# Attention scheduled only among the down-projection's matmuls, SiLU from its own activation table, and layer norms as two VectorE instructions

## The chip, the cores and the metric

One Trainium2 chip, 8 cores. Each core computes one of the 8 batch entries with the same program; no data passes between cores. The metric is the device time in microseconds of the slowest core. The text uses the profile's names: PE is TensorE, DVE VectorE, ACT ScalarE, POOL GpSimd, SP SyncE.

## The reference

One encoder layer on 4096 tokens of width 1024 with 16 meta tokens put ahead of them. Cut to what matters here:

```python
h = layer_norm(concat(meta, x), ln_in_g, ln_in_b)
z = h @ w_in                                   # pooled part, c_q, c_kv, k_rope, gate logits
y_pool = multiscale_pool(v_pool) @ p_pool      # trailing means over 2, 4, 8, 16 tokens
y_mla = attention(rms_norm(c_q), rms_norm(c_kv), k_rope) @ p_mla   # 8 heads, causal by chunks of 64
g = sigmoid(g_logit + b_gate)
h = layer_norm(ALPHA * h + (g[0] * y_pool + g[1] * y_mla) @ w_out, ln1_g, ln1_b)
a = h @ w_up                                   # 1024 -> 2 * 2816
c = a[t-2] * w0 + a[t-1] * w1 + a[t] * w2 + b  # per channel
f = (silu(c_gate) * c_up) @ w_down             # 2816 -> 1024
out = layer_norm(ALPHA * h + f, ln2_g, ln2_b)[16:]
```

## The kernel before, in words

The tokens go in tiles: tile -1 is the 16 meta tokens, tiles 0 to 7 (`NT` = 8) have T = 512 tokens in 4 slabs of 128 rows, slab `s` in `htm[s]`. Tile -1 and tile 0 pass through the mixer first, while POOL has all 58 weight units read in f32 and written to memory in bf16 (`cast_weights`, L1078). We call this the prelude. Then comes, for each tile `i`:

- `front1(i+1)`: the transposed input of tile i+1 and its input projection; then the transposes of tile i's normed rows (`hbn`, 4 slabs) and `mean_squares`.
- `period(i)`: the feed-forward part of tile i, with the attention of tile i+1 laid among its matmuls. `stage_order(i, NT)` (L130 and on) writes this order out as a list of tokens; PE, ACT and DVE all walk the same list and each issues its own share of a token. The dense tokens are the 352 matmuls of the up-projection (22 column blocks `jc`, two branches, 8 steps each) and 176 of the down-projection (2 halves, 22 steps `kc`, 4 slabs). An attention item is one block of 128 keys for one head, a ("score", k) and two items later its ("value", k) (`AHEAD` = 2). A weight says how much of the attention goes ahead of each dense token: 0 for the first 64 and the last 8, 1.0 in the up-projection, 3.5 in the down-projection. By that about a third of the items lie among the up-projection's matmuls. `front2` of tile i+1 (queries, keys, values) stands at token 32, the pooling `windows`, and the input norm of tile i+2 (`xstat`, `xnorm`, `xcast`) at tokens 360 and on.
- `merge(i+1)`: gates, the two branches and the output projection, on PE some 190 matmuls in 8 rounds `m` and then 64; meanwhile DVE does the last layer norm of tile i, slab `m` in round `m`.

Tile j's attention has for each head one item of meta keys, 4j of past keys, and 4 of its own keys, the last four 512, 384, 256 and 128 queries wide. So its share grows from tile to tile. For each item PE does the score into PSUM bank 2 or 3 (L417), ACT the exponential into one of three `pt` buffers (L664, and a small clearing at L668 for own keys), PE the value product into bank 0 or 1, one for each parity of the head (L435). At a head's end DVE does `head_end`: a reciprocal (L903) and a product (L906). The past keys and values come through two slots `kslots`, each loaded by SP when the unit in it is used up (L1232, L1234). Dense groups take PSUM banks 4 to 7 in a period and 2 to 7 elsewhere (`banks.span`).

The convolution and gate of one `jc`: ACT writes the last tap of each branch from PSUM (`convolve`, L709), DVE adds the two others (L966, L969) and the two columns carried over from the tile before (L973), for each branch. SiLU is a tanh on ACT (`half_gate`, L715) and DVE's (tanh + 1) * c (L979); a last product by the up branch (L985) goes to `arena`. The result is twice the true one, so the residual is scaled by 2 * ALPHA (L1002) and the epsilon of the norm is 4 * EPS.

A layer norm: DVE's `statistics` (L785 to L788), POOL's `inverse_deviation` (L1084, L1087), DVE's `normalize` (L793), and then the scale by g and the shift by b: for the input norm and the last norm these are two POOL sums over 128x1024 (`scale_shift`, L1093, L1096), after which POOL issues the store; for the middle norm DVE makes both (L947, L950) and writes `hbn`, and POOL later adds b to `htm` for the residual (`mixer_shift`, L1132). POOL's queue in order, in `gpsimd_program`: the four `mixer_shift`, the input norms of tile i+2, then for each slab `output_norm` with its store and `load_residual` of the slab before, which waits for that store.

In the last tile nothing is laid among the matmuls. The down-projection ends with the 4 slabs of half 1 together, and then come the four statistics, the four norms and the stores.

SP loads six 512 KB tables of g and b (`lnbc`) before any weight.

## Time and profile before

| | us |
|---|---|
| median of 3 runs | 3128.47 |
| lowest and highest | 3120.13, 3184.61 |
| the profiled execution | 3117.89 |
| its spans, core by core | 3096.2 to 3116.3 |
| span of the core shown (core 3) | 3116.3 |
| prelude, to the first up-projection | 481.3 |
| seven periods with attention | 1739.4 |
| seven merges with `front1` | 688.8 |
| last period, without attention | 160.6 |
| from its last matmul to the end | 46.2 |

The rows are of the slowest core of one profiled execution. "Busy" counts time in which the engine has an instruction, and of two that overlap the time once. In a timeline a row may stand for several instructions in a row ("x12"), and the bracket at its end tells how long the engine was idle before it and what ended that. The granted clock is a share of 2.4 GHz; between the two levels it is a mean over the stretch. A row of the windows view has the stretch and its length, then for PE, PEld, DVE, ACT and POOL the busy time and (x) the instructions, the granted clock, the share of the DMA engines in use, and GB/s. A row of waits has who waited for whom, the sum, how many times, and the longest.

### The profile page before, as it was taken

The page shows a single profiled execution, that of the slowest core. Times are in us where ns is not written, and L with a number is a line of the kernel's source. Part 1 is how long each engine was busy: PE and PEld are TensorE (multiplying, and loading weights), DVE is VectorE, ACT ScalarE, POOL GpSimd, SP SyncE. Part 2 cuts the span into 40 slices and gives each one's busy share as a digit, 9 for nine tenths or more (in the row PEclk, how much of TensorE's full clock was granted, in tenths as well). Part 3 has the DMA queues.
Part 4 walks back from the last instruction along what each step waited for, and adds up shares of the span by engine and source line. Part 5 has one row for each costly group of instructions (what it writes and reads, how often), then busy time and mean ns, then how long its engine had stood idle before and what let it go on. Part 6 is the DMA issues. An engine that isn't in the chain of part 4 may idle for free.

```text
span 3116.3 us, 43294 instructions; the slowest of 8 cores (3096.2 to 3116.3 us)
## 1 busy us (share of the span) xinstructions
PE 2391.5 (77%) x11008; PEld 1011.5 (32%) x11008; DVE 1920.5 (62%) x2804; ACT 1440.0 (46%) x2911; POOL 628.0 (20%) x652
## 2 busy tenths in 40 slices
PE   0054468778877888798888988888898889898663
PEld 0021124333332333333333333333333334333221
DVE  1125337876787568756776578646775468524871
ACT  0024215532554346543666266753777348782230
POOL 2202201144004400332013400422012300103013
PEclk9996689989998999989999999999999999999897
DMA  8999873345333543444445433454444444344221
GB/s 161 147 213 174 134 161 104 115 130 192 122 100 113 173 152 117 119 146 165 131 110 164 174 125 111 136 164 147 137 118 136 151 150 126 108 109 158 92 85 57
DMA packets 131833, 422.77 MB, mean 136 GB/s; under 512 B 16000, under 2 KB 23424, under 8 KB 130736
## 3 DMA queue, kind: packets, MB, share of 16 engines
q1 hardware_dynamic: 103904, 303.87, 32.2%
q0 software_dynamic: 20320, 94.94, 14.4%
q10 hardware_dynamic: 7376, 21.19, 2.4%
q8 instruction: 105, 1.72, 0.2%
q14 instruction: 128, 1.05, 0.1%
HBM read 401.43 MB, written 77.92 MB: 154 GB/s over the span
## 4 chain that ended last, share of the span: by engine, by line
PE 35%; DVE 28%; DMA 12%; issue 11%; POOL 8%; ACT 4%; DVEq 1%; another core or an unknown queue 0%; SPq 0%; ACTq 0%; POOLq 0%
PE ps L307 11%; PE ps L515 7%; DVE sb_cv L969 7%; DVE sb_cv L966 7%; PE ps L417 5%; PE ps L435 5%; DMA sb_wslot<-wtb 4%; PE ps L499 4%; DVE sb_rec L903 3%; DVE sb_cv L979 3%; POOL sb_htm L1096 2%; POOL sb_htm L1093 2%; PE ps L475 2%; DMA sb_kslot<-kvv 2%; DMA sb_xr<-x 2%
## 5 line engine op out<-in xcount | busy, mean ns | idle before, releaser
L499 PE MATMUL ps<-sb_hTh,sb_wslot 128*128 128x512 bf16 x2816 | 775.4, 392 | 73.7 <-DVE sb_cv L969 57.4
L664 ACT ACTIVATE sb_pt<-ps 128x512 bf16<-128x512 f32 (+5 forms) x1224 | 676.4, 560 | 311.5 <-PE ps L417 275.5
L515 PE MATMUL ps<-sb_wslot,sb_arena 128*128 128x512 bf16 x1408 | 493.3, 391 | 82.1 <-DVE sb_htm L1002 50.7
L307 PE MATMUL ps<-sb_hTx,sb_wslot 128*128 128x512 bf16 (+2 forms) x1872 | 427.2, 379 | 121.7 <-DMA sb_wslot<-wtb 92.8
L499 PEld LDWEIGHTS ps<-sb_hTh,sb_wslot 128*128 128x128 bf16 x2816 | 271.6, 100 | 430.9 <-issue 160.9
L709 ACT ACTIVATE sb_cv<-ps,sb_consts 128x512 f32<-128x512 f32 x352 | 274.6, 780 | 277.0 <-DVE sb_arena L985 233.2
L417 PE MATMUL ps<-sb_qa,sb_kslot 96*128 96x512 bf16 x896 | 349.6, 390 | 63.0 <-ACT sb_pt L664 42.7
L435 PE MATMUL ps<-sb_pt,sb_kslot 128*128 128x512 bf16 x896 | 349.6, 390 | 0.0
L903 DVE RECIPROCAL sb_rec<-ps 64x512 f32<-64x512 f32 (+1 forms) x72 | 217.0, 3014 | 181.5 <-PE ps L435 178.4
L966 DVE SCALAR_TENSOR_TENSOR sb_cv<-ps,sb_consts,sb_cv 128x511 f32<-128x511 f32 x352 | 262.6, 746 | 78.0 <-ACT sb_cv L709 77.2
L307 PEld LDWEIGHTS ps<-sb_hTx,sb_wslot 128*128 128x128 bf16 (+1 forms) x1872 | 177.1, 104 | 349.9 <-issue 183.2
L969 DVE SCALAR_TENSOR_TENSOR sb_cv<-ps,sb_consts,sb_cv 128x510 f32<-128x510 f32 x352 | 263.4, 748 | 37.4 <-DVE sb_cv L966 0.9
L686 ACT ACTIVATE sb_cv<-ps,sb_consts 128x512 f32<-128x512 f32 (+1 forms) x144 | 92.3, 642 | 379.2 <-PE ps L307 371.1
L515 PEld LDWEIGHTS ps<-sb_wslot,sb_arena 128*128 128x128 bf16 x1408 | 138.5, 100 | 232.5 <-issue 123.6
L1084 POOL TENSOR_SCALAR sb_stat<-sb_stat 128x1 f32<-128x1 f32 (+1 forms) x98 | 25.5, 260 | 841.0 <-DVE sb_stat L788 806.8
L1144 POOL TENSOR_TENSOR sb_hadd<-sb_halo,sb_consts 128x2 f32<-128x2 f32 (+1 forms) x29 | 11.1, 384 | 842.1 <-DVE sb_cv L973 713.0
L307 PE MATMUL ps<-sb_cn,sb_wslot 128*128 128x512 bf16 (+1 forms) x288 | 81.6, 429 | 112.1 <-DVE sb_arena L852 34.5
L417 PEld LDWEIGHTS ps<-sb_qa,sb_kslot 96*128 96x128 bf16 x896 | 88.2, 98 | 227.6 <-issue 168.6
L985 DVE TENSOR_TENSOR sb_arena<-sb_cv 128x512 bf16<-128x512 f32 x176 | 122.4, 695 | 31.6 <-DVE sb_cv L979 31.6
L475 PE MATMUL ps<-sb_wslot,sb_arena 128*128 128x512 bf16 (+1 forms) x528 | 118.6, 383 | 5.1 <-DMA sb_wslot<-wtb 3.3
L979 DVE SCALAR_TENSOR_TENSOR sb_cv<-sb_cv 128x512 f32<-128x512 f32 x176 | 121.8, 692 | 0.9 <-issue 0.6
L435 PEld LDWEIGHTS ps<-sb_pt,sb_kslot 128*128 128x128 bf16 x896 | 89.2, 100 | 101.3 <-issue 12.5
(107 smaller groups left out, 2831.8 us busy)
## 6 DMA issues: line engine op xcount, KB each, us to landing
sb_wslot<-wtb SPq DMA_DIRECT2D x454, 512.0 KB, 4.2
wtb<-wts POOLq DMA_DIRECT2D x54, 512.0 KB, 29.3
sb_kslot<-kvv SPq DMA_DIRECT2D x96, 256.0 KB, 4.8
sb_kslot<-kvk SPq DMA_DIRECT2D x96, 192.0 KB, 3.6
sb_xr<-x ACTq DMA_DIRECT2D x32, 512.0 KB, 6.1
res<-sb_xr POOLq DMA_DIRECT2D x32, 512.0 KB, 4.9
sb_htm<-res POOLq DMA_DIRECT2D x32, 512.0 KB, 7.0
out<-sb_htm POOLq DMA_DIRECT2D x32, 512.0 KB, 4.4
```

The source lines that it names most:

```text
L307: ins = pe.matmul(ps[b][0:lhsT(i).shape[1], 0:Tt], lhsT=lhsT(i), rhs=rhs(i), start=i == 0, stop=i == n - 1)
L417: pe.matmul(ps[b][0:M, n0:Tt], lhsT=K, rhs=qa[0:96, h * T + n0:h * T + Tt], start=True, stop=True).then_inc(*S.up("pe_scored", ("s", j, k)))
L435: pe.matmul(ps[o][:, n0:Tt], lhsT=V, rhs=pt[k % NP][0:M, n0:Tt], start=first, stop=last).then_inc(*S.up("pe_valued", ("pv", j, k)))
L475: ins = pe.matmul(ps[b][0:R, :], lhsT=arena[:, (8 + kc) * T + s * 128:(8 + kc) * T + s * 128 + R], rhs=wo[kc // 4][:, (kc % 4) * 512:(kc % ...
L499: ins = pe.matmul(ps[b][:, :], lhsT=wu[:, kc * 256 + br * 128:kc * 256 + (br + 1) * 128], rhs=hTh[:, kc * T:(kc + 1) * T], start=kc == 0, ...
L515: ins = pe.matmul(ps[b][:, :], lhsT=arena[:, kc * T + s * 128:kc * T + (s + 1) * 128], rhs=wd[:, (kc % 4) * 512:(kc % 4 + 1) * 512], start ...
L664: act.activation(out=p[0:M, n0:Tt], in_=ps[2 + k % 2][0:M, n0:Tt], func=AF.Exp, scale=ATTN_SCALE).then_inc(*S.up("act_exped", sig))
L709: act.activation(out=c[:, 0:T], in_=p[:, :], func=AF.Identity, bias=cst(C_CB + ch), scale=cst(C_CW + 88 + ch)).then_inc(*S.up("act_conv", ...
L903: dve.reciprocal(out=rec[0:64, 0:Tt], in_=o[64:128, 0:Tt]).then_inc(*S.up("dve_attn", ("rec", j, h)))
L966: dve.scalar_tensor_tensor(out=c[:, 1:T], in0=p[:, 0:T - 1], scalar=cst(C_CW + 44 + ch), in1=c[:, 1:T], op0=ALU.mult, op1=ALU.add).then_in ...
L969: dve.scalar_tensor_tensor(out=c[:, 2:T], in0=p[:, 0:T - 2], scalar=cst(C_CW + ch), in1=c[:, 2:T], op0=ALU.mult, op1=ALU.add).then_inc(*S. ...
L979: dve.scalar_tensor_tensor(out=cv[d][:, 0:T], in0=cv[d][:, 0:T], scalar=1.0, in1=cv[2 + d][:, 0:T], op0=ALU.add, op1=ALU.mult).then_inc(*S ...
```

## The change

Five parts.

A. The order. `stage_order` gives weight 1 to the dense tokens from 356 to 520 and 0 to all others: the whole attention of tile i+1 lies among the down-projection's matmuls. The up-projection's groups take PSUM banks 0 to 7, and the down-projection's 4 to 7.

B. The gate. ACT computes SiLU itself; DVE's instruction at L979 is gone. The buffers `cv` are laid in pairs, so that one instruction adds the carried columns of both branches. Nothing is doubled any more in the feed-forward part.

C. The norms. `normalize` is now `center` ((h - mean) * g) and `spread` (h * rstd + b), each one scalar_tensor_tensor of 128x1024 on DVE. POOL's `scale_shift` and `mixer_shift` are gone; `residual_l1` is four more `spread` for the residual, on DVE at the start of the down-projection.

D. The last tile. Half 1 of the down-projection goes slab by slab, and statistics and norm of a slab follow it at once.

E. The start. SP loads the two tables of the input norm first, and the other four behind the first six weight units.

```diff
-    dense += [("down", half, kc, s) for half in range(2) for kc in range(NFC) for s in range(4)]
+    dense += [("down", 0, kc, s) for kc in range(NFC) for s in range(4)]
+    if i < NT - 1:
+        dense += [("down", 1, kc, s) for kc in range(NFC) for s in range(4)]
+    else:
+        dense += [("down", 1, kc, s) for s in range(4) for kc in range(NFC)]
...
-    first, last = 4 * 16, len(dense) - 8
-    weight = [0.0 if n < first or n >= last else (1.0 if n < 352 else 3.5) for n in range(len(dense))]
+    first, last = 356, len(dense) - 8
+    weight = [1.0 if first <= n < last else 0.0 for n in range(len(dense))]
...
+                banks.span(0, 8)
                 for tok in ORDER[i]:
+                    if tok == ("down", 0, 0, 0):
+                        banks.span(4, 8)
...
-            def half_gate(i, jc):
+            def silu(i, jc):
                 d = jc % 2
-                act.wait_ge(*S.at(("cwh", i, jc, 0)))
-                act.activation(out=cv[d][:, 0:T], in_=cv[2 + d][:, 0:T], func=AF.Tanh, scale=0.5).then_inc(
-                    *S.up("act_silu", ("tanh", i, jc)))
+                act.wait_ge(*S.at(("cwh", i, jc)))
+                act.activation(out=cv[d][:, 0:T], in_=cv[2 + d][:, 0:T], func=AF.Silu).then_inc(
+                    *S.up("act_silu", ("silu", i, jc)))
...
+            def center(j, tag, s, buf, gi):
...
+                dve.wait_ge(*S.at(("agg", tag, j, s)))
+                dve.scalar_tensor_tensor(out=buf[0:R, :], in0=buf[0:R, :], scalar=st_(tag, s, 12, 1, R), in1=lnbc[gi][0:R, :],
+                                         op0=ALU.subtract, op1=ALU.mult).then_inc(*S.up("dve_centered", ("cen", tag, j, s)))
+
+            def spread(j, tag, s, buf, gi, out, sem, key):
...
+                dve.wait_ge(*S.at(("cen", tag, j, s)))
+                dve.wait_ge(*S.at(("rstd", tag, j, s)))
+                dve.scalar_tensor_tensor(out=out[0:R, :], in0=buf[0:R, :], scalar=st_(tag, s, 15, 1, R), in1=lnbc[gi + 1][0:R, :],
+                                         op0=ALU.mult, op1=ALU.add).then_inc(*S.up(sem, key))
...
+                    center(j, "l1", s, htm[s], 2)
+                    spread(j, "l1", s, htm[s], 2, hbn[s], "dve_hb", ("hb", "l1", j, s))
+
+            def residual_l1(j):
+                for s in range(4):
+                    spread(j, "l1", s, htm[s], 2, htm[s], "dve_normed", ("nrm", "l1", j, s))
...
+                if br == 1:
+                    dve.wait_ge(*S.at(("cw0", i, jc, 1)))
+                    dve.wait_ge(*S.at(("hadd", i) if i > 0 else ("hadd0", jc)))
+                    both = cc[1 + jc % 2][:].rearrange("p (b t) -> p b t", b=2)[:, :, 0:2]
+                    dve.tensor_tensor(out=both, in0=both, in1=hadd_v[:, :, jc, :], op=ALU.add).then_inc(
+                        *S.up("dve_conv", ("cwh", i, jc)))
...
             def product(i, jc):
                 d = jc % 2
-                dve.wait_ge(*S.at(("tanh", i, jc)))
-                dve.scalar_tensor_tensor(out=cv[d][:, 0:T], in0=cv[d][:, 0:T], scalar=1.0, in1=cv[2 + d][:, 0:T],
-                                         op0=ALU.add, op1=ALU.mult).then_inc(*S.up("dve_glu", ("gated", i, jc)))
...
                         product(i, NFC - 1)
-                        dve.wait_ge(*S.at(("aff", "l1", i, 3)))
+                        residual_l1(i)
...
-                        dve.scalar_tensor_tensor(out=h, in0=h, scalar=2.0 * ALPHA, in1=ps[BK[("down", i, s, half)]][:, :],
+                        dve.scalar_tensor_tensor(out=h, in0=h, scalar=ALPHA, in1=ps[BK[("down", i, s, half)]][:, :],
...
+                        if i == NT - 1 and half == 1:
...
+                            statistics(i, "l2", s, htm[s])
+                            if s > 0:
+                                normalize(i, "l2", s - 1, htm[s - 1])
...
-            def scale_shift(j, tag, s, h, gi):
...
-            def mixer_shift(j, s):
...
-                for s in range(4):
-                    mixer_shift(i, s)
...
+            load_norm(0)
...
             for key in wfirst:
                 load_weights(key)
+            load_norm(1)
+            load_norm(2)
```

## Rows read from the trace of the kernel before

**Rows 1.** The page's busy time of each engine, with its share of the span and instructions.
```profile
PE 2391.5 (77%) x11008; PEld 1011.5 (32%) x11008; DVE 1920.5 (62%) x2804; ACT 1440.0 (46%) x2911; POOL 628.0 (20%) x652
```

**Rows 2.** Windows, first and last of seven periods with attention, and all seven's sum.
```profile
481.30:701.40 220.10, 173.37 (x1055) 75.92 (x1052) 176.23 (x250) 109.55 (x261) 62.44 (x118) 0.93 0.37 117
...
2535.20:2817.00 281.80, 254.13 (x1098) 102.99 (x1096) 153.85 (x230) 217.12 (x432) 12.80 (x10) 0.96 0.40 115
sum 1739.40, PE 1485.63 PEld 610.85 DVE 1210.58 ACT 1129.02 POOL 272.65; mean PE 212.23 PEld 87.26 DVE 172.94 ACT 161.29 POOL 38.95
```

**Rows 3.** Windows: the prelude, the up-projections of period 3 and of the last, the tail.
```profile
0.00:481.30 481.30, 190.62 (x1039) 84.46 (x1040) 157.75 (x271) 96.70 (x225) 94.87 (x126) 0.85 0.88 163
1467.40:1609.00 141.60, 120.56 (x503) 48.70 (x502) 113.60 (x188) 90.76 (x197) 1.80 (x2) 0.93 0.39 119
2909.50:3019.70 110.20, 83.76 (x352) 32.27 (x352) 90.50 (x160) 41.01 (x62) 0.00 (x0) 0.98 0.31 101
3070.10:3116.30 46.20, 0.01 (x1) 0.00 (x0) 10.86 (x20) 0.00 (x0) 24.53 (x20) 0.55 0.11 45
```

**Rows 4.** Timeline of DVE, last period: the first step, and later one column block.
```profile
2914.19 0.75 DVE L966 SCALAR_TENSOR_TENSOR sb_cv<-ps,sb_consts,sb_cv 128x511 f32<-128x511 f32 x1 [5.03 <-ACT sb_cv L709]
...
2921.26 0.69 DVE L985 TENSOR_TENSOR sb_arena<-sb_cv 128x512 bf16<-128x512 f32 x1 [0.17 <-DVE sb_cv L979]
2921.87 0.75 DVE L966 SCALAR_TENSOR_TENSOR sb_cv<-ps,sb_consts,sb_cv 128x511 f32<-128x511 f32 x1
2922.72 0.75 DVE L969 SCALAR_TENSOR_TENSOR sb_cv<-ps,sb_consts,sb_cv 128x510 f32<-128x510 f32 x1
...
2923.75 0.75 DVE L966 SCALAR_TENSOR_TENSOR sb_cv<-ps,sb_consts,sb_cv 128x511 f32<-128x511 f32 x1
...
2925.64 0.69 DVE L979 SCALAR_TENSOR_TENSOR sb_cv<-sb_cv 128x512 f32<-128x512 f32 x1
2926.50 0.69 DVE L985 TENSOR_TENSOR sb_arena<-sb_cv 128x512 bf16<-128x512 f32 x1 [0.17 <-DVE sb_cv L979]
```

**Rows 5.** Timeline of DVE, period 3, first convolution step behind front2.
```profile
1499.61 0.75 DVE L966 SCALAR_TENSOR_TENSOR sb_cv<-ps,sb_consts,sb_cv 128x511 f32<-128x511 f32 x1 [9.41 <-ACT sb_cv L709]
```

**Rows 6.** Groups by shape on ACT: convolution, tanh, and the table loads at the tanh.
```profile
L709 ACT ACTIVATE sb_cv<-ps,sb_consts 128x512 f32<-128x512 f32 x352 | 274.6, 780 | 277.0 <-DVE sb_arena L985 233.2 <-PE ps L499 42.8 <-issue 0.2
...
L715 ACT ACTIVATE sb_cv<-sb_cv 128x512 f32<-128x512 f32 x176 | 109.6, 623 | 2.5 <-DVE sb_cv L973 2.4
...
L715 ACT ACT_TABLE_LOAD x7 | 9.0, 1283 | 2.4 <-DVE sb_cv L973 2.3
```

**Rows 7.** Timeline of PE: 57 matmuls of the output projection in one run.
```profile
1766.55 12.46 PE L475 MATMUL ps<-sb_wslot,sb_arena 128*128 128x512 bf16 x57 [0.22 <-DVE sb_arena L922]
```

**Rows 8.** Timeline of ACT, period 6: twelve exponentials in one run.
```profile
2696.31 7.76 ACT L664 ACTIVATE sb_pt<-ps 128x512 bf16<-128x512 f32 x12 [0.26 <-PE ps L417]
```

**Rows 9.** Waits of PE in the down-projection of period 6.
```profile
PE ps L417 <- DMA sb_kslot<-kvv: 6.9, 6, 2.5
```

**Rows 10.** Groups by shape: the head's reciprocal, and the sum by b on DVE.
```profile
L903 DVE RECIPROCAL sb_rec<-ps 64x512 f32<-64x512 f32 x64 | 215.0, 3359 | 180.8 <-PE ps L435 178.4 <-issue 0.7
...
L950 DVE TENSOR_TENSOR sb_qa<-sb_htm,sb_lnbc 128x1024 bf16<-128x1024 f32 x32 | 39.2, 1225 | 3.7 <-DVE sb_htm L947 0.5
```

**Rows 11.** Waits of DVE in the down-projection of period 3.
```profile
DVE sb_cv L876 <- POOL sb_htm L1132: 10.0, 1, 10.0
```

**Rows 12.** Timeline of DVE in merge 4, round 3: the sum of the two branches.
```profile
1741.37 1.75 DVE L922 TENSOR_TENSOR sb_arena<-sb_cv 128x512 bf16<-128x512 f32 x1
```

**Rows 13.** Windows, the sum over all seven merges with front1.
```profile
sum 688.80, PE 589.47 PEld 266.24 DVE 438.88 ACT 170.67 POOL 226.72; mean PE 84.21 PEld 38.03 DVE 62.70 ACT 24.38 POOL 32.39
```

**Rows 14.** Waits of DVE, then of PE, in merge 4.
```profile
DVE sb_htm L793 <- POOL sb_stat L1087: 11.6, 3, 5.0
...
PE ps L307 <- DVE sb_cv L915: 3.9, 2, 2.0
```

**Rows 15.** Timeline of POOL: its last instruction, the last store.
```profile
3108.75 0.65 POOL L1121 DMA_DIRECT2D out<-sb_htm  x1 [0.56 <-POOL sb_htm L1096]
```

More of the change, by code:

```diff
@@ L229, in build_once @@
         oT = sb("oT", [128, 4 * T], BF16)
-        cv = [sb(f"cv{i}", [128, 528], F32) for i in range(6)]
+        cc = [sb(f"cc{i}", [128, 1056], F32) for i in range(3)]
         vp = sb("vp", [128, 4 * 528], F32)
@@ L510, in period @@
                         if s == 0 and kc % 4 == 0:
-                            wd = unit((i, "w", U_DN + 6 * half + kc // 4))
+                            wd[kc // 4] = unit((i, "w", U_DN + 6 * half + kc // 4))
                         if s == 0 and half == 0:
@@ L525, in period @@
                     elif tok[0] == "front2":
-                        banks.span(2, 8)
                         front2(i + 1)
-                        banks.span(4, 8)
                     elif tok[0] == "score":
@@ L559, in tensor_program @@
                     pe.wait_ge(*S.at(("hT", "l1", i, c2)))
-                banks.span(4, 8)
                 period(i)
@@ L804, in x_cast @@
                 R = size(j)[2]
[L805 removed]
+                dve.wait_ge(*S.at(("nrm", "in", j, s)))
                 if j == 0 and s == 0:
@@ L1062, in vector_program @@
                     merge(i + 1)
-            for s in range(4):
-                if NT > 1:
-                    dve.wait_ge(*S.at(("nrm", "l2", NT - 2, s)))
-                dve.wait_ge(*S.at(("res2", NT - 1, s, 1)))
-                statistics(NT - 1, "l2", s, htm[s])
-            for s in range(4):
-                normalize(NT - 1, "l2", s, htm[s])
+            normalize(NT - 1, "l2", 3, htm[3])
         def gpsimd_program(pool):
@@ L1088, in inverse_deviation @@
                     *S.up("pool_stat", ("rstd", tag, j, s)))
-            def scale_shift(j, tag, s, h, gi):
-                R = size(j)[2]
-                pool.wait_ge(*S.at(("nrm", tag, j, s)))
-                pool.tensor_tensor(out=h[0:R, :], in0=h[0:R, :], in1=lnbc[gi][0:R, :], op=ALU.mult).then_inc(
-                    *S.up("pool_affine", ("affg", tag, j, s)))
-                pool.wait_ge(*S.at(("affg", tag, j, s)))
-                pool.tensor_tensor(out=h[0:R, :], in0=h[0:R, :], in1=lnbc[gi + 1][0:R, :], op=ALU.add).then_inc(
-                    *S.up("pool_affine", ("aff", tag, j, s)))
             def input_norm(j, s):
@@ L1196, in gpsimd_program @@
                     halo_sums(i + 1, 0, NFC)
-                for s in range(4):
-                    mixer_shift(i, s)
                 if i + 2 < NT:
@@ L1235, in load_past, with load_norm @@
                     *S.dma(f"past_in{sl}", ("landed", key)))
-            for i in range(6):
-                sp.dma_start(out=lnbc[i][:], in_=lnbc_d[i]).then_inc(*S.dma("lnbc_in", ("landed", "lnbc")))
+            def load_norm(n):
+                for i in (2 * n, 2 * n + 1):
+                    sp.dma_start(out=lnbc[i][:], in_=lnbc_d[i]).then_inc(*S.dma(f"norm_in{n}", ("landed", "lnbc", n)))
+            load_norm(0)
             if table is None:
```

59 lines of the change are left out of this document (24 added, 35 removed).

## The prediction

> **What bounds the kernel now.** I read the page first: PE is busy for 77% of the span, DVE for 62%, ACT for 46% [rows 1]. No engine is full, so the windows view comes next, cut at the stages. The prelude takes 481.3 us with the DMA engines 0.88 busy; the seven periods with attention 1739.4 us, the seven merges 688.8 us; the last period 160.6 us; and behind the last matmul come 46.2 us without PE [rows 2, 3, 13]. The periods grow from 220.1 to 281.8 us [rows 2], as the attention does.
>
> The third view is the timeline of DVE in an up-projection. In the last period nothing is laid among the matmuls, and still it takes 110.2 us [rows 3], where PE needs 352 x 0.216 = 76 us: 57 matmuls in a run take 12.46 us, the last one's own length 0.38 taken off that is 0.216 us each [rows 7]. DVE sets the pace: from one L985 to the next it is 2926.50 - 2921.26 = 5.24 us, with no gap but the 0.17 us from one dependent instruction to the next [rows 4]. 22 x 5.24 = 115 us. It begins 2914.2 - 2909.5 = 4.7 us behind PE [rows 3, 4]. In a period with attention it has more in it: 12 instructions of front2's ropes of 0.69 us, the length of a 512-wide one [rows 4], 8.5 us with their gaps; 9.4 us in which DVE waits for ACT, which is busy with front2's copies [rows 5], and two head ends of 3.36 + 0.69 us [rows 4, 10], 8 us. That is 4.7 + 115 + 8.5 + 9.4 + 8 = 146 us; PE's part of period 3 ends at 141.6 us [rows 3], and DVE's end of the up-projection lies some 6 us behind. So in the up-projection DVE is the bound although attention gives PE work to do there. In the down-projection it is PE with waits at its edges, and in the early periods DVE again, which stands 10.0 us for POOL's `mixer_shift` [rows 11].
>
> In the merges the fourth view, the waits, shows DVE waiting 11.6 us for POOL's statistics, and PE in turn 3.9 us for DVE [rows 14]: POOL's next rstd is queued behind its two big sums.
>
> **A and B, up-projection.** Per column block DVE loses L979, which is 2926.50 - 2925.64 = 0.86 us [rows 4]. It also loses the first L973 and the gap ahead of it: L969 to the next L966 is 2923.75 - 2922.72 = 1.03 us [rows 4] and becomes some 0.64, as between two instructions that don't wait for each other. 5.24 - 0.86 - 0.39 = 4.0 us. ACT has two L709 and one SiLU in that time, and SiLU is ready 0.9 us after the carry, while DVE comes to the product 1.5 us after it; that is the cover of the new wait. PE needs 16 x 0.216 = 3.46 us, so DVE stays the bound. New chain to DVE's end of the up-projection: 4.7 + 8.5 + 9.4 + 22 x 4.0 = 111 us (period 0 has 16 small matmuls more per block, so 114). The 9.4 stays, as front2 stays at its token.
>
> What no row shows is SiLU's length. The tanh takes 0.62 us [rows 6]. I take the same; it may be up to 0.6 us longer before DVE waits for it, and were it twice as long, each block would get some 0.1 us longer. From below it can gain nothing, as DVE is the bound. The Trainium skill has it that all functions run at one element per cycle and lane (ScalarE: Activation LUTs, Step-by-step: what each stage is for), which would make it equal.
>
> SiLU's table is loaded in the place of the tanh's, and one load more is needed ahead of the first exponential: 1.28 us [rows 6], seven times, 9 us, all of it on the path, since ACT has nothing in stock there. The Trainium skill puts a switch at about 2.66 us with the drain (ScalarE: Activation LUTs, What ACT_TABLE_LOAD costs); by that it would be 19 us. The row has 1.28 us, and PE's records show no longer hole, so I keep 9.
>
> **A, down-projection.** From DVE's end of the up-projection on, PE has 176 x 0.216 = 38.0 us of dense work and the whole attention of tile j: 8 heads x 2 x (1 + 4j + 2.5) x 0.216 = 3.46 x (3.5 + 4j). With j = 1 to 7 that makes 64, 78, 92, 105, 119, 133, 147 us at the full clock. To that I add:
> - the own blocks, where ACT has exponentials and clearings and PE narrow matmuls: 1.3 us a head, 10 us a period;
> - waits for past keys. Period 6 has 6.9 us of them for two thirds of its heads [rows 9]. A slot's refill takes as long as before, and the items meanwhile go by faster: at present an item takes (7.76 - 0.6) / 11 = 0.65 us [rows 8], two attention matmuls and one dense one; then there is one dense matmul for 1.6 items, 0.57 us. Six items lie between a unit's release and the next one's need, so a wait grows by 0.5 us. I take 5, 16 and 18 us for j = 5, 6, 7;
> - 2 us at the start and 2.5% for stretches at the lower clock level.
>
> An item can't go faster than score, exponential and release of its bank allow: 0.38 [rows 7], 0.60 [rows 8] and some 0.19 for the two hand-overs (one on DVE costs 0.17 [rows 4]) make 1.17 us for two items, 0.585 us for one. So 0.57 is at this bound, and it is the term that I trust least. Bounds: 0.57 with no growth of the waits (-25 us over all), and 0.65 as now for the 952 items of past keys and meta (+65 us).
> For j = 1 DVE is the bound: 8 heads x 4.07 = 33 us; by the lengths of [rows 4, 10] 14 window instructions 11, four `spread` 5, the input's norms and casts 19, residuals 5; and waits 10: about 83 us. In sum 83 + 93 + 105 + 119 + 139 + 164 + 180 = 883 us.
> Periods: 114 + 6 x 111 + 883 = 1663 against 1739 us [rows 2]: -76.
>
> **Last period and tail (B, D).** Chain 4.7 + 88 + 1 us and a down-projection of 40 us: 134 against 160.6 us [rows 3]: -26. Bounds -30 and -18: half 1 by slabs needs all six weight units at once. Behind the last matmul now come residual 0.7, statistics 1.5, `spread` and its wait for rstd 2.8, and the store, 3116.3 - 3108.75 = 7.5 us [rows 15]: 12.5 against 46.2 us [rows 3]: -34. The other slabs' 4.7 us each lie beside 22 matmuls of 4.75 us.
>
> **C, merges.** A scalar_tensor_tensor of 128x1024 has no row; the nearest is the sum of that size, 1.23 us [rows 10], and both stream one element per cycle by the 128x512 rows (0.69 and 0.69, [rows 4]). So a norm takes 2.5 us of DVE, and with gates and statistics 6.1 us in rounds 1 to 4 against PE's 24 x 0.216 = 5.2. It falls behind by some 4 us; two spare PSUM banks and the rounds 5 to 7 take that up. What goes: POOL's two sums between one rstd and the next, so PE's 3.9 us of waits [rows 14] with 2 us at the lower clock behind them; some 3 us where `wo` stands for residuals that come late, as their load is queued on POOL behind the same sums; and the sum of the branches goes from 1.75 us [rows 12] back to 0.69, the length of the same shape when POOL stands still [rows 4]. -8.5 in six merges, and -13 in the last one, where the middle norm lies open: -64 against 688.8 us [rows 13]. Bounds -30 and -85.
>
> The windows' sums in the down-projection are of the same kind and lie beside POOL's sums too. What they gain is in the 11 us above for j = 1, and hidden behind PE from j = 2 on.
>
> **E and C, prelude.** Its DMA engines are 0.88 busy [rows 3], and the bytes stay the same. At most 0.12 x 481 = 58 us can go; POOL's queue no longer holds casts back behind its sums, and the first norm doesn't wait for 3 MB. I take -15, bounds 0 and -40.
>
> **Sum.** 3117.9 - 76 - 26 - 34 - 64 - 15 + 9 = 2912 us for the profiled execution. That one lies 10.6 us under the median of the three runs, so I forecast 2920 us.
>
> **Rivals.**
> 1. Attention is paced by the loop of score, exponential and bank, not by PE. For it: only two score banks, and the 0.585 us bound is just above the pace wanted. Against it: in period 6 ACT and PE ran at 0.65 with hardly a gap [rows 8]. If the pace stays at 0.65 us, the price is 952 x 0.07 = 67 us: 2985 us.
> 2. The up-projection gives more than thought, because DVE's waits for ACT behind front2 [rows 5] shrink by 4 us without exponentials in ACT's queue, 28 us, and the prelude gives 40 us: some 2865 us.
> 3. Slower than before. The attention without dense matmuls between loses PE's overlap: if each item waits out the whole chain and the clock falls to 1.2 GHz in such stretches, two items take a score of 0.6, an exponential of 0.6 and a value product of 0.6, an item 0.9 us. 1176 items x 0.33 = +390 us: about 3300 us. It turns the result from 0.75 us per item on. Against it: 0.65 with a granted clock of 0.96 in period 6 [rows 2, 8].
> 4. The gate's new table doesn't serve the convolution's scaled copies. Then ACT would have two more loads per block, 2.56 us on 0.78 + 0.78 + 0.62 = 2.2 us of work [rows 6]: 4.8 us per block in place of 4.0, and with the waits of its chain 5.3: 176 blocks x 1.3 = +230 us, 3150 us, no difference to be seen. Against it: 352 scaled copies at L709 lie now between 176 tanh with 7 loads in all [rows 6]. The Trainium skill says that identity and copy stand in every set (ScalarE: Activation LUTs, Table sets).
>
> **How the numbers follow.** The forecast's case 0.62, rival 1 0.2, rival 2 0.12, rival 3 0.03, rival 4 0.03. The bounds of the unknown terms (pace +67 and -25, merges +34 and -21, prelude +15 and -25, last period +8) seldom fall together: down they sum to 71 us, of which I take 55, up to 124, of which I take 70. That makes 2865 to 2990 and holds rivals 1 and 2. Faster by over 2%, which is about what a measurement of this kernel tells from no change, means under 3066 us. Cases of forecast, rivals 1 and 2 lie there: 0.94. Same 0.03, slower 0.03.
>
> **What would show it.** Right: L985 to L985 some 4.0 us in an up-projection; up-projections of 105 to 110 us and nearly equal in all periods; down-projections growing from some 85 to 180 us; POOL busy at well under half of its 628 us [rows 1]; merges near 90 us; 12 us behind the last matmul; 7 table loads more. Wrong: an up-projection above 120 us (ACT or front2 is the bound), an item above 0.62 us in period 6 (rival 1), loads at every block (rival 4), merges at 98 us with PE waiting for DVE.

## The result, and the profile after it

The changed kernel takes 3030.31 us (median of 4 runs, 2999.33 to 3189.84), the kernel before on the same chip 3125.33 us. The ratio is 0.962 (0.957 to 0.967): faster by 3.8%, where 2920 us (ratio 0.934) was forecast and 2990 us was the upper end. In some executions four of the eight cores run at a lower clock; the medians given here hold such executions, the ratios leave them out, and of the kernel in experiment 5 only the profiled execution is without. So what follows goes by the ratios and by the profiled executions: 3117.89 us before and 2999.33 us after, a difference of 119 us where 206 were forecast.

First the page, as in [rows 1]:

```profile
PE 2397.5 (80%) x11008; PEld 1008.7 (34%) x11008; DVE 1794.1 (60%) x2516; ACT 1484.1 (50%) x2919; POOL 253.7 (8%) x490
```

POOL has lost 374 us, and DVE 126 us with 288 instructions less. The windows view is cut as in [rows 2, 3, 13]: prelude, first and last period with attention, the seven periods' sum, the seven merges' sum, the last up-projection, its down-projection, the tail.

```profile
0.00:481.20 481.20, 192.49 (x1039) 85.25 (x1040) 170.33 (x275) 96.81 (x225) 60.47 (x108) 0.84 0.89 163
481.20:667.90 186.70, 170.48 (x1056) 76.71 (x1052) 156.63 (x214) 111.87 (x262) 35.09 (x106) 0.95 0.45 138
...
2452.60:2765.20 312.60, 269.35 (x1098) 102.98 (x1096) 138.72 (x190) 222.97 (x433) 3.16 (x6) 0.94 0.37 104
sum 1733.50, PE 1513.59 PEld 607.63 DVE 1078.96 ACT 1169.29 POOL 98.70; mean PE 216.23 PEld 86.80 DVE 154.14 ACT 167.04 POOL 14.10
...
sum 632.10, PE 571.17 PEld 263.71 DVE 439.16 ACT 170.79 POOL 88.92; mean PE 81.60 PEld 37.67 DVE 62.74 ACT 24.40 POOL 12.70
...
2846.80:2942.90 96.10, 83.31 (x361) 35.89 (x362) 80.56 (x133) 47.17 (x67) 0.00 (x0) 0.91 0.36 118
2942.90:2980.20 37.30, 36.89 (x168) 16.27 (x166) 17.10 (x24) 0.00 (x0) 2.21 (x5) 0.99 0.28 92
2980.20:2997.80 17.60, 0.02 (x1) 0.00 (x0) 8.00 (x9) 0.00 (x0) 3.45 (x7) 0.63 0.22 90
```

The merges give 57 us, the last period 160.6 - 133.4 = 27, the tail 29. That is 113 of the 119 us. The prelude of this core gives nothing, and the seven periods give 6 us: the first is 33 us shorter, the last 31 us longer [rows 2]. So the part of the change that touches the most code moved almost nothing. Each period cut at DVE's last product of the up-projection (L985 before, L1005 after) shows that this is a balance of two large numbers. The sums of the seven up-projections and of the seven down-projections, before:

```profile
sum 1038.00, PE 866.17 PEld 358.17 DVE 833.79 ACT 664.11 POOL 45.79; mean PE 123.74 PEld 51.17 DVE 119.11 ACT 94.87 POOL 6.54
...
sum 698.80, PE 616.87 PEld 252.07 DVE 376.79 ACT 462.38 POOL 226.85; mean PE 88.12 PEld 36.01 DVE 53.83 ACT 66.05 POOL 32.41
```

and after, with the first and the last down-projection:

```profile
sum 754.20, PE 644.31 PEld 282.22 DVE 638.51 ACT 449.99 POOL 44.29; mean PE 92.04 PEld 40.32 DVE 91.22 ACT 64.28 POOL 6.33
...
589.20:667.90 78.70, 70.59 (x310) 29.01 (x310) 65.30 (x65) 45.44 (x105) 8.94 (x12) 0.92 0.49 140
...
2561.00:2765.20 204.20, 178.18 (x698) 63.84 (x697) 47.51 (x42) 158.67 (x297) 0.17 (x1) 0.95 0.35 86
sum 976.70, PE 866.68 PEld 324.82 DVE 440.46 ACT 716.77 POOL 54.41; mean PE 123.81 PEld 46.40 DVE 62.92 ACT 102.40 POOL 7.77
```

284 us come out of the up-projections, and 278 go into the down-projections. The up-projection does what was forecast. One column block on DVE, last period:

```profile
2877.91 0.68 DVE L1005 TENSOR_TENSOR sb_arena<-sb_cc 128x512 bf16<-128x512 f32 x1
2878.51 0.74 DVE L988 SCALAR_TENSOR_TENSOR sb_cc<-ps,sb_consts,sb_cc 128x511 f32<-128x511 f32 x1
...
2880.28 0.16 DVE L997 TENSOR_TENSOR sb_cc<-sb_cc,sb_hadd 128x4 f32<-128x4 f32 x1 [0.17 <-DVE sb_cc L991]
...
2881.90 0.68 DVE L1005 TENSOR_TENSOR sb_arena<-sb_cc 128x512 bf16<-128x512 f32 x1
```

From product to product it is 3.99 us against 5.24 [rows 4], with no wait for SiLU. In the down-projection the timeline of PE, period 6, shows what the forecast missed:

```profile
2610.24 0.38 PE L422 MATMUL ps<-sb_qa,sb_kslot 96*128 96x512 bf16 x1
2610.45 0.38 PE L440 MATMUL ps<-sb_pt,sb_kslot 128*128 128x512 bf16 x1
2610.67 0.38 PE L523 MATMUL ps<-sb_wslot,sb_arena 128*128 128x512 bf16 x1
2610.89 0.38 PE L422 MATMUL ps<-sb_qa,sb_kslot 96*128 96x512 bf16 x1
2611.11 0.38 PE L440 MATMUL ps<-sb_pt,sb_kslot 128*128 128x512 bf16 x1
2611.51 0.38 PE L422 MATMUL ps<-sb_qa,sb_kslot 96*128 96x512 bf16 x1
```

Two items go by from one L422 to the next but one: 1.27 us. Their five matmuls follow each other by 0.216 us, 1.08 us in all, and then PE stands 0.19 us. On ACT in the same stretch:

```profile
2610.77 4.44 ACT L669 ACTIVATE sb_pt<-ps 128x512 bf16<-128x512 f32 x7 [0.16 <-PE ps L422]
```

The score begins at 2610.24, its exponential at 2610.77, and seven of them take 4.44 us, 0.64 each, when one is 0.60 long. The exponential ends at 2611.37 (2610.77 + 0.60), and the next score into that bank begins at 2611.51. So the loop over a bank is 0.53 + 0.60 + 0.14 = 1.27 us.

### The profile page after: what moved, and what is told of

Same layout as the page of the kernel before. It is cut to its first block, busy times and chain, and to the rows that moved or that the text cites. A ratio compares the mean times of both kernels' runs of the same rounds, so it can differ in the third digit from the quotient of the medians.

```text
span 2997.8 us, 42174 instructions; the slowest of 8 cores (2952.1 to 2997.8 us)
## 1 busy us (share of the span) xinstructions
PE 2397.5 (80%) x11008; PEld 1008.7 (34%) x11008; DVE 1794.1 (60%) x2516; ACT 1484.1 (50%) x2919; POOL 253.7 (8%) x490
## 4 chain that ended last, share of the span: by engine, by line
PE 45%; DVE 19%; DMA 15%; issue 11%; ACT 6%; another core or an unknown queue 2%; POOL 1%; DVEq 1%; SPq 0%; ACTq 0%; POOLq 0%
PE ps L312 17%; DVE sb_cc L988 7%; PE ps L523 7%; PE ps L422 7%; PE ps L440 6%; DMA sb_kslot<-kvv 5%; DMA sb_wslot<-wtb 5%; DVE sb_cc L991 4%; PE ps L480 3%; ACT sb_pt L669 3%; PE ps L507 3%; DMA sb_xr<-x 2%; DMA res<-sb_xr 2%; DVE sb_rec L924 2%
## 5 line engine op out<-in xcount | busy, mean ns | idle before, releaser
L507 PE MATMUL ps<-sb_hTh,sb_wslot 128*128 128x512 bf16 x2816 | 618.0, 381 | 1.6 <-DVE sb_hTh L980 1.2
L523 PE MATMUL ps<-sb_wslot,sb_arena 128*128 128x512 bf16 x1408 | 519.3, 401 | 118.9 <-DVE sb_cc L991 89.6
L422 PE MATMUL ps<-sb_qa,sb_kslot 96*128 96x512 bf16 x896 | 361.5, 404 | 67.9 <-DMA sb_kslot<-kvv 45.3
L714 ACT ACTIVATE sb_cc<-ps,sb_consts 128x512 f32<-128x512 f32 x352 | 273.3, 776 | 142.0 <-DVE sb_arena L1005 102.1
L991 DVE SCALAR_TENSOR_TENSOR sb_cc<-ps,sb_consts,sb_cc 128x510 f32<-128x510 f32 x352 | 263.4, 748 | 38.4 <-DVE sb_cc L988 2.3
L988 DVE SCALAR_TENSOR_TENSOR sb_cc<-ps,sb_consts,sb_cc 128x511 f32<-128x511 f32 x352 | 262.8, 747 | 36.6 <-ACT sb_cc L714 35.7
L691 ACT ACTIVATE sb_cc<-ps,sb_consts 128x512 f32<-128x512 f32 (+1 forms) x144 | 92.4, 644 | 316.8 <-PE ps L312 302.3
L720 ACT ACTIVATE sb_cc<-sb_cc 128x512 f32<-128x512 f32 x176 | 111.1, 631 | 182.5 <-DVE sb_cc L997 182.4
L422 PEld LDWEIGHTS ps<-sb_qa,sb_kslot 96*128 96x128 bf16 x896 | 89.6, 100 | 298.8 <-issue 279.6
L1106 POOL TENSOR_SCALAR sb_stat<-sb_stat 128x1 f32<-128x1 f32 (+1 forms) x98 | 58.7, 599 | 1386.2 <-DVE sb_stat L793 1384.2
L1005 DVE TENSOR_TENSOR sb_arena<-sb_cc 128x512 bf16<-128x512 f32 x176 | 120.2, 683 | 11.9 <-ACT sb_cc L720 11.9
L790 DVE BATCH_NORM_STATS2 sb_stat<-sb_xr 128x6 f32<-128x512 f32 (+1 forms) x33 | 22.8, 692 | 173.0 <-DMA sb_xr<-x 172.4
```

Of the source, the lines that this page charges most:

```text
L422: pe.matmul(ps[b][0:M, n0:Tt], lhsT=K, rhs=qa[0:96, h * T + n0:h * T + Tt], start=True, stop=True).then_inc(*S.up("pe_scored", ("s", j, k)))
L507: ins = pe.matmul(ps[b][:, :], lhsT=wu[:, kc * 256 + br * 128:kc * 256 + (br + 1) * 128], rhs=hTh[:, kc * T:(kc + 1) * T], start=kc == 0, ...
L523: ins = pe.matmul(ps[b][:, :], lhsT=arena[:, kc * T + s * 128:kc * T + (s + 1) * 128], rhs=wd[kc // 4][:, (kc % 4) * 512:(kc % 4 + 1) * 51 ...
L714: act.activation(out=c[:, 0:T], in_=p[:, :], func=AF.Identity, bias=cst(C_CB + ch), scale=cst(C_CW + 88 + ch)).then_inc(*S.up("act_conv", ...
L988: dve.scalar_tensor_tensor(out=c[:, 1:T], in0=p[:, 0:T - 1], scalar=cst(C_CW + 44 + ch), in1=c[:, 1:T], op0=ALU.mult, op1=ALU.add).then_in ...
L991: dve.scalar_tensor_tensor(out=c[:, 2:T], in0=p[:, 0:T - 2], scalar=cst(C_CW + ch), in1=c[:, 2:T], op0=ALU.mult, op1=ALU.add).then_inc(*S. ...
```

## The experiments

Ratios are to the kernel before, measured beside each run, with their 95% intervals. Sums of up- and down-projections are of each run's slowest core, cut as above.

**1. B without A.** The changed kernel with the old order and its banks.

```diff
-    first, last = 356, len(dense) - 8
-    weight = [1.0 if first <= n < last else 0.0 for n in range(len(dense))]
+    first, last = 4 * 16, len(dense) - 8
+    weight = [0.0 if n < first or n >= last else (1.0 if n < 352 else 3.5) for n in range(len(dense))]
```

> The changed kernel with the order of before put back (attention among the up-projection's matmuls too, a third of the items, weights 1.0 and 3.5, PSUM banks 4 to 7), all other parts of the change kept. Theory 1 (the attention crowded into the down-projection is paced by the loop of score, exponential and release of the bank, 1.27 us for two items, and the up-projection's idle PE time is no longer used, so part A gives back what the gate and the norms gain): about 2870 us, periods with attention 1590 us in sum in place of 1723. Theory 2 (the order is a gain, and the down-projection is long only because of waits for past keys and the lower clock behind them): 3000 us or more.

Measured: ratio 1.026 (1.024 to 1.028), 3202 us. Theory 1 missed. The time lies where theory 2 put it, at 3000 us or more, but not for theory 2's reason. The groups on ACT say why:

```profile
L720 ACT ACT_TABLE_LOAD x141 | 180.9, 1283 | 71.4 <-DVE sb_cc L997 70.1
L669 ACT ACT_TABLE_LOAD x140 | 179.6, 1283 | 4.2 <-PE ps L422 1.7
```

SiLU and the exponential are not served by one table, where the tanh and the exponential were: the up-projections, now with both in turn, take 1243 us, while the down-projections stay at 694. The rule of the Trainium skill (ScalarE: Activation LUTs, Table sets: the hidden batching unit), to batch calls by set and not by function, is what this run breaks: 281 loads and 360 us of ACT against 15 loads at these two lines in the changed kernel. So A and B are no two choices; B needs A. What the order alone is worth this run can't say.

**2. A without B, on the kernel before.** The same lines the other way round, and nothing else of the change.

```diff
-    first, last = 4 * 16, len(dense) - 8
+    first, last = 356, len(dense) - 8
```

> The kernel before with the new order alone (weights 0 up to token 356, banks 0 to 7 in the up-projection), gate and norms as before. Theory 1: up-projections of 138 us each, down-projections as long as in the changed kernel, 970 to 990 us in sum: periods 1950 us, about 3330 us in all, slower by 6 to 7%. By the prices of the prediction (down-projections 883 us) it would be 3240 us. Theory 2: under 3130 us.

Measured: ratio 1.052 (1.048 to 1.056), slower as theory 1 said, 3286 us, between its 3330 and the 3240 of the prediction's prices. Up-projections 933 us (-105), down-projections 955 us (+256). With the tanh gate a block still costs DVE 5.24 us [rows 4], so taking attention out of it gives little. From here to the changed kernel the up-projections fall by 179 us, with B and its paired carry, and C and E beside them.

**3. Shorter exponentials.** In past and meta keys' items the exponential covers 256 of 512 queries, the rest of the buffer is zero: half of that softmax is left out.

```diff
+                hi = Tt if kind == "own" or Tt < T else T // 2
-                act.activation(out=p[0:M, n0:Tt], in_=ps[2 + k % 2][0:M, n0:Tt], func=AF.Exp, scale=ATTN_SCALE).then_inc(
+                act.activation(out=p[0:M, n0:hi], in_=ps[2 + k % 2][0:M, n0:hi], func=AF.Exp, scale=ATTN_SCALE).then_inc(
```

> The changed kernel, but the exponential of past and meta keys covers only 256 of the 512 queries, so the output is not the reference's; all waits and matmuls stay. It makes the loop for two items some 0.27 us shorter. Theory 1 (loop): items of past keys go at PE's own pace, 1.08 to 1.14 us for two in place of 1.27, minus 60 us, of which longer waits for past keys take 10 to 20 back: 2950 to 2960 us. Theory 2 (past keys): the items wait that much longer for their keys, within 15 us of the changed kernel.

Measured: ratio 0.954 (0.949 to 0.958), 2983 us, against the changed kernel's 0.962 (0.957 to 0.967): some 25 us less, between the two theories, and the intervals touch. Its profiled execution had 2961.57 us. Where the items go faster, the waits for key slots grow (58 us in its waits against 45), so this run alone couldn't tell the loop from the keys.

**4. Three key slots.** `NK` from 2 to 3; the room comes from `rec`, laid into an unused part of another buffer.

```diff
-NK = 2
+NK = 3
-        rec = sb("rec", [64, T], F32)
+        rec = vmeta[64:128, :].bitcast(F32)
```

> The changed kernel with three slots for past keys and values in place of two (the head's reciprocal goes to an unused part of another buffer to make room). Theory 1: the waits of PE for past keys, 45 us in the changed kernel, go, and a part of the low clock behind them, some 15 us: minus 40 to 60 us, but the pace inside a unit stays 1.27 us for two items. Theory 2: minus 80 us or more, with two items at 1.14 us or less.

Measured: ratio 0.940 (0.938 to 0.942), 2934 us: 67 us less than the changed kernel by the ratios, a little more than theory 1's 40 to 60, and less than theory 2's 80. The waits of PE in the down-projection of period 6, changed kernel, and then with three slots:

```profile
PE ps L422 <- DMA sb_kslot<-kvv: 16.4, 13, 2.7
PE ps L422 <- ACT sb_pt L669: 4.4, 7, 1.6
```
```profile
PE ps L422 <- ACT sb_pt L669: 4.8, 10, 1.6
```

The waits for keys are gone, and this down-projection is 182.0 instead of 204.2 us. That is 6 us more than the wait itself, and its granted clock rises from 0.95 to 0.98:

```profile
2516.00:2698.00 182.00, 172.15 (x698) 61.76 (x697) 47.57 (x42) 158.25 (x297) 0.16 (x1) 0.98 0.35 94
```

On the other cores the gain over the wait is smaller: the waits are 12.7 to 16.4 us, the down-projection of period 6 falls from 196.0 to 204.2 us, by core, to 182.0 to 182.3. Two items still take 1.27 us.

**5. A and B both taken back,** the rest of the change kept (C, D, E and the paired carry): the lines of experiment 1, the doubled scales (2 * ALPHA, 4 * EPS) of the kernel before, and

```diff
-                act.activation(out=cv[d][:, 0:T], in_=cv[2 + d][:, 0:T], func=AF.Silu).then_inc(
+                act.activation(out=cv[d][:, 0:T], in_=cv[2 + d][:, 0:T], func=AF.Tanh, scale=0.5).then_inc(
...
+                dve.scalar_tensor_tensor(out=cv[d][:, 0:T], in0=cv[d][:, 0:T], scalar=1.0, in1=cv[2 + d][:, 0:T],
+                                         op0=ALU.add, op1=ALU.mult).then_inc(*S.up("dve_glu", ("gated", i, jc)))
```

> The changed kernel with parts A and B taken back (old order and banks, tanh gate with its product on DVE, 2 * ALPHA and 4 * EPS), but the paired carry, C, D and E kept. Theory 1: A and B together are a trade that gives back what it takes: the changed kernel has 285 us less in the up-projections and 274 us more in the down-projections. Without them the paired carry alone saves 0.39 us in each of 154 blocks, 60 us, and the merges, the tail and the last period keep their gain (59 + 29 + 9). Then this kernel is at 3121 - 60 - 59 - 29 - 9 - 5 = 2960 us, no slower than the changed kernel (2999 to 3030). Theory 2: A and B are worth what the prediction said, some 76 us beside the pair's share or more; then it is above 3020 us. In both: up-projections of some 140 us, down-projections as before, 77 to 125 us.

Measured: 2953.27 us in the profiled execution, beside 3117.35 us of the kernel before, a ratio of 0.947 without an interval. The slowest of cores 0 to 3 took 2943 to 2957 us in each of its five executions, against 2989 and 3007 us in the two executions of the changed kernel that its ratio rests on. Theory 1 holds: without A and B the kernel is no slower than with them. Its periods, then its up- and down-projections:

```profile
sum 1686.10, PE 1474.03 PEld 613.98 DVE 1187.89 ACT 1136.96 POOL 96.96; mean PE 210.58 PEld 87.71 DVE 169.70 ACT 162.42 POOL 13.85
...
sum 1000.40, PE 860.35 PEld 362.49 DVE 805.55 ACT 674.22 POOL 44.43; mean PE 122.91 PEld 51.78 DVE 115.08 ACT 96.32 POOL 6.35
...
sum 681.50, PE 609.78 PEld 250.16 DVE 382.34 ACT 458.70 POOL 52.53; mean PE 87.11 PEld 35.74 DVE 54.62 ACT 65.53 POOL 7.50
```

1686 us against 1733.5 with A and B. The paired carry and the norms without POOL are worth 53 us in the periods (1739.4 before), and A with B costs 47. That doesn't hang on the core shown: by core the down-projections sum to 661 to 682 us here and to 960 to 977 in the changed kernel, and the up-projections to 1000 to 1003 and 751 to 754.

**6. The same with three key slots.** This asks whether experiment 5 only shows the key waits.

> The kernel with A and B taken back and the rest kept, with three key slots. It had 2953 us, and its down-projections 673 us with waits for keys in the last two periods. Theory 1: the slots take some 7 us of waits out of each of the last two periods and little elsewhere: 2953 - 15 = 2938 us (2930 to 2948), equal to the changed kernel with three slots (2934): A and B are then worth nothing with or without these waits. Rival: A and B are worth 20 us or more once keys don't wait: this one stays above 2953 us.

Measured: 2933 us, ratio 0.937 (0.932 to 0.941), beside 0.940 (0.938 to 0.942) of experiment 4. Equal within what is measured: once keys don't wait, A and B are worth nothing that shows, neither way.

**7. Shorter exponentials with three slots.** The edits of 3 and 4 together; half of the softmax of these items is left out again.

> Three key slots, and the exponentials of past and meta keys over 256 of the 512 queries; the other 256 columns of the buffers hold zeros, so half of the attention's softmax is left out. With two slots the same cut gave only 16 us, as the waits for keys grew from 45 to 58 us. Theory 1 (the pace of the attention is the loop of score, exponential and bank, 1.27 us for two items): the exponential gets some 0.27 us shorter, the loop 1.0 us, and PE's five matmuls (1.08 us) set the pace. The seven down-projections fall from 918 us by 50 to 70 us, to some 855 us, and the time from 2934 to 2865 to 2885 us. Rival (low clock and the edges of the phase make the loss): the down-projections fall by less than 20 us, 2915 us or more.

Measured: ratio 0.929 (0.924 to 0.934), fastest run 2899 us. The sum of the down-projections is 889.8 us against 919.9, so 30 us of the 50 to 70 that theory 1 wanted, and 33 us on cores 0 to 3. The mechanism is as it said, and the timeline of PE, period 6, shows it:

```profile
2603.64 0.38 PE L422 MATMUL ps<-sb_qa,sb_kslot 96*128 96x512 bf16 x1
...
2604.30 0.38 PE L422 MATMUL ps<-sb_qa,sb_kslot 96*128 96x512 bf16 x1
2604.51 0.38 PE L440 MATMUL ps<-sb_pt,sb_kslot 128*128 128x512 bf16 x1
2604.73 0.38 PE L422 MATMUL ps<-sb_qa,sb_kslot 96*128 96x512 bf16 x1
```

Two items now take 1.09 us, the five matmuls and no gap. So the gap of 0.19 us was the loop's. It is smaller in sum than 476 pairs x 0.19, because an item with a dense matmul beside it takes PE 3 x 0.216 = 0.65 us anyway: the loop costs only where there are more items than dense matmuls, in the late periods. An estimate from these rows: 200, 232 and 264 items on 164 dense matmuls make PE's own pace 0.61, 0.585 and 0.57 us in periods 4, 5 and 6. Against the loop's 0.635, times the 168, 200 and 232 items of past keys and meta, that is 4, 10 and 16 us, 30 in all. On core 0 these three down-projections fall by 6.5, 9.9 and 15.8 us.

**8. The pooling windows later,** with three slots.

```diff
-            marks[360 + 28 * g] = [("window", g)]
+            marks[(360, 446, 466, 486)[g]] = [("window", g)]
```

> The kernel with three key slots, and the four pooling windows spread over the down-projection (dense tokens 360, 446, 466, 486 instead of 360, 388, 416, 444). Theory 1: at the switch to half 1 PE waits for DVE, which has windows and the input norm ahead of half 0's residuals; with the windows behind the switch DVE comes earlier, in the short periods above all: 3 us in each of seven periods, 2934 - 20 = 2915 us (2905 to 2925). Rival: DVE's work is the same in sum, and what is taken from half 0 comes back as a wait in half 1: 2930 to 2940 us.

Measured: 2936 us, ratio 0.942 (0.939 to 0.944), beside experiment 4's 0.940 (0.938 to 0.942). The rival: nothing moved. PE still waits for DVE's residuals at the switch to half 1; its waits between 1489.3 and 1622.3 us, in period 3:

```profile
PE ps L523 <- DVE sb_htm L1023: 6.2, 2, 4.2
```

With three slots alone it is 7.0 us, and 6.6 in the changed kernel. What DVE has ahead of these residuals beside the windows wasn't taken away.

**9. front2 in 14 parts,** most of them 16 dense tokens of the up-projection apart, with three slots. In period 0 POOL's `store_keys` moves from behind block 10 to behind block 16.

```diff
-        marks[2 * 16] = [("front2",)]
+        for part in range(14):
+            at = 32 + 8 * part if part < 2 else 48 + 16 * (part - 2)
+            marks[at] = [("front2", part)]
```

> The kernel with three key slots, and the queries, keys and values of the next tile (front2) computed in 14 parts spread over the up-projection instead of in one piece at dense token 32. Theory 1: in one piece its copies stand ahead of the convolution's on ACT, and DVE waits 9.4 us for them in each up-projection; spread out, a part is 1 to 2 us of ACT's work and hides in ACT's spare time. Up-projections of some 99 instead of 107 us: 2934 - 7 x 8.5 = 2874 us (2865 to 2890). Rival: ACT's spare time is needed for SiLU, or PE is the bound with front2's matmuls between the blocks: under 3 us each, 2915 to 2935 us.

Measured: 2904 us, ratio 0.932 (0.930 to 0.934), some 27 us under experiment 4's ratio: half of what theory 1 wanted, and more than the rival's. In period 5 of the changed kernel DVE waits 4.0 us behind front2:

```profile
DVE sb_cc L988 <- ACT sb_cc L714: 4.0, 1, 4.0
```

With front2 in parts no such row is left, and the seven up-projections fall from 751.8 to 725.6 us, 3.7 us each. I had taken the 9.4 us of [rows 5] for the changed kernel too; without exponentials in ACT's queue the wait was already 4.0. Experiments 8 and 9 together:

> Three key slots, windows later and front2 spread together. Theory 1: the gains add, as one is in the up-projection and the other in the down-projection: 2934 - 20 - 60 = 2855 us (2840 to 2875). Rival: one of them gives nothing; 2875 to 2920 us.

gave 2905 us, ratio 0.933 (0.930 to 0.936), the same as 9 alone.

**10. Both gates in one period.** Experiment 9, and in periods 3 to 6 (`LATE` = 3) the last 7 column blocks, from block 15 on (`MIX` = 15), have the tanh gate and some attention among them.

```diff
+    if more and i >= LATE:
+        rate, attn_n = 0.44, len(attn)
+        below = (attn_n - rate * (352 - 16 * MIX)) / sum(weight)
+        weight = [rate if 16 * MIX <= n < 352 else below * w for n, w in enumerate(weight)]
...
+                if mixed(i, jc, NT):
+                    act.activation(out=cv[d][:, 0:T], in_=cv[2 + d][:, 0:T], func=AF.Tanh, scale=0.5).then_inc(
```

> The kernel with three slots and front2 spread, but in the periods 3 to 6 the last 7 column blocks of the up-projection have the tanh gate (with one product more on DVE) and 0.44 attention tokens ahead of each dense one, 3.5 items a block. Theory 1: such a block costs DVE 0.86 us and a share of a head end (0.4 us) and takes 3.5 items of 0.63 us out of the down-projection: gain 2.2 - 1.3 = 0.9 us, 28 blocks, 2904 - 25 = 2880 us (2870 to 2890); no table load more. Rival: the blocks get as slow as those of the kernel before with its attention (5.3 to 6.2 us), and the gain is nothing: 2895 to 2915 us.

Measured: 2862 us, ratio 0.914 (0.908 to 0.920), the fastest of all. The periods' sum is 1605.7 us against 1646.8 in experiment 9. It gains 41 us, more than the 25 expected, although 8 table loads came on top (12 at the gate and 11 at the exponential) where none was expected. The down-projection of period 6 is 161.9 us with a granted clock of 0.99.

**11. More of the same:** 12 such blocks in five periods, and the parts of front2 8 tokens apart.

```diff
-MIX, LATE = 15, 3
+MIX, LATE = 10, 2
```

> As the kernel with 7 mixed blocks in four periods (2862 us, 11 us less in each of them, 1.6 us a block, where 0.9 was expected), now with 12 blocks (from the tenth on) in five periods, and the 14 parts of front2 8 dense tokens apart instead of 16. Theory 1 (while DVE is the bound there, PE's idle time beside the up-projection takes attention at little cost): 5 blocks more in four periods and 12 in a fifth at 1.6 us each, 51 us, less some 5 for the front2 parts closer together: 2862 - 46 = 2816 us (2800 to 2835). Rival: head ends and exponentials come to lie on DVE's and ACT's bound as in the kernel before, and nothing more is gained: 2850 to 2870 us.

Measured: 2886 us, ratio 0.925 (0.921 to 0.928), 24 us slower than experiment 10 in the medians, and above the rival's 2850 to 2870 us too. The rival's mechanism is there. The waits of DVE in the up-projection of period 6:

```profile
DVE sb_cc L1030 <- ACT sb_cc L750: 8.6, 11, 1.9
```

ACT has the exponentials, the gate and front2's copies in one stretch again, and DVE waits for its convolution, 4.1 us in experiment 10. But period 6 as a whole is no longer for it (276.0 us against 275.8). The loss lies in the others: periods 3 to 5 are 8.1, 3.9 and 5.1 us longer, and periods 0 and 1, which have no block with both, 2.5 and 6.2 us. So the closer parts of front2 cost something by themselves. The two edits weren't tried apart.

## Why the prediction was right and wrong

- **Direction, C and the last period: right, with sizes near.** Merges -57 us (forecast -64, within its bounds): DVE's wait of 11.6 us for POOL's statistics in merge 4 [rows 14] is 0.7 us, and the sum of the two branches takes 0.69 us at each of its eight instructions in merge 4, not 1.75 [rows 12]. A norm step of 128x1024 took 1.27 and 1.28 us, near the 1.23 of the nearest row [rows 10]. The Trainium skill says that a VectorE instruction with two inputs in SBUF and a GpSimd instruction that reads SBUF lock a shared pair of ports against each other for a whole instruction (SBUF — State Buffer, SBUF: two separate sides); by that the lengthening leaves with POOL's sums, and this trace agrees (1.75 and 0.69 us). Last period -27 (forecast -26).
- **The tail: 17.6 us, forecast 12.5.** The term left out is the queue on DVE. The norm of slab 2 is issued behind the statistics of slab 3:

```profile
2981.08 0.68 DVE L1023 SCALAR_TENSOR_TENSOR sb_htm<-sb_htm,ps 128x512 f32<-128x512 f32 x1
...
2983.38 1.26 DVE L801 SCALAR_TENSOR_TENSOR sb_htm<-sb_htm,sb_stat,sb_lnbc 128x1024 f32<-128x1024 f32 x1
2984.81 1.28 DVE L809 SCALAR_TENSOR_TENSOR sb_htm<-sb_htm,sb_stat,sb_lnbc 128x1024 f32<-128x1024 f32 x1 [0.17 <-DVE sb_htm L801]
...
2988.40 1.28 DVE L809 SCALAR_TENSOR_TENSOR sb_htm<-sb_htm,sb_stat,sb_lnbc 128x1024 f32<-128x1024 f32 x1 [1.11 <-POOL sb_stat L1109]
```

  It takes 2.7 us ahead of slab 3's own norm, where then 1.11 us go in waiting for POOL's rstd, and slab 3's residual begins 0.9 us behind the last matmul.
- **The prelude: forecast -15, measured nothing on the slowest core.** Its DMA engines are 0.89 busy, as before. The cores differ: the first up-projection begins at 469 to 486 us before and at 458 to 481 after, 8 us earlier in the mean of the eight. Part E wasn't tried by itself.
- **The up-projection: right in the block, too high in the sum.** 4.0 us a block was forecast and 3.99 measured. The up-projection is 107.7 us on average (forecast 111), because the wait behind front2 is 4.0 us and not 9.4. That was rival 2's mechanism: true, and outweighed.
- **The down-projection: the step that failed.** Forecast 883 us, measured 976.7; so the periods gained 6 us where 76 were forecast. The forecast let the items go at PE's own pace, 0.57 us in period 6, with a bound of 0.585 us from the loop ("So 0.57 is at this bound"). The loop's three parts were taken as 0.38 + 0.60 + 0.19 = 1.17 us for two items; they are 0.53 + 0.60 + 0.14 = 1.27, 0.635 us an item. The latency from a score's start to its exponential is 0.15 us longer than the score's row, and I had put 0.19 for both hand-overs together. This is rival 1, which had 0.2 and 2985 us. It had the right mechanism, but experiment 7 gives the loop only some 30 us of its 67. It charged 0.07 us to all 952 items (0.65 less 0.57 would be 0.08), and the pace of 0.57 holds in period 6 alone; up to period 3 PE is slower than the loop.
- **The rest of that gap,** 94 us in all: key waits were planned at 39 us and come to 45 in PE's waits, but the third slot takes 57 away (experiment 4, 976.7 to 919.9; 50 in the mean of the eight cores), 18 more than planned. With 30 for the loop, some 45 us stay. I had 2.5% for the clock, 21 us; the seven windows show a granted clock of 0.91 to 0.95, and in experiment 4 the last one has 0.98. I had 2 us a period for edges; PE waits for DVE's residuals 6.0, 6.6, 4.5 and 6.6 us in periods 0 to 3. How the 45 us divide between these two wasn't separated, and their cause stays open to that extent.
- **Table loads: 8 more, forecast 7.** They take 1283 ns each, and the one at 588.32 in the changed kernel begins 0.02 us behind the instruction ahead of it and is followed by its exponential 0.02 us after its end. The Trainium skill adds a drain of about 1.4 us to each switch (ScalarE: Activation LUTs, What ACT_TABLE_LOAD costs); by that the eight would be some 21 us, an estimate, and by the rows they are 10. Around this load the trace has no gap of that size.
- **Rivals 3 and 4** didn't come; the scaled copies at L714 have no load, and an item took 0.635 us where rival 3 wanted 0.9. What no rival named is experiment 1's: the gate's table doesn't serve the exponential, which is harmless in this change only because A keeps the two apart.

What I didn't ask is whether the two halves of the change are worth anything together. The prediction priced the up-projection and the down-projection each with its own sum and subtracted: 780 us (seven up-projections, 1038 before) and 883 us (698.8 before), -258 and +184. An error of a tenth in either eats the whole gain. Measured were -284 and +278.

## What to carry to other kernels

When work is moved from a stage where one engine is the bound to a stage where another is, price the pace of the moved work in its new place by every loop that it goes around, each hand-over with its own row. The start-to-start of consumer behind producer, not the producer's length, is the number. Then try the change without the move: here the norms, the new tail and the paired carry gave the whole gain (experiment 5), and the move gave nothing until front2 was spread and the idle time of PE in the up-projection was filled again in part (experiments 9 and 10). Whether the kernel without A and B would gain as much from front2 in parts wasn't tried, so nothing here shows that the move is needed for 2862 us. An activation function from another table is free only if nothing on that engine alternates with it.
